# The last expert's rows of a mixture-of-experts layer: two bounded indirect writes to the outputs in place of an accumulate and a final copy

## The chip, the cores and the metric

One core of one Trainium2 chip runs the whole program. The metric is the device time of one execution in microseconds (us), the median of several runs. Engines are named as in the profile: PE is TensorE's matmul, PEld its weight load, DVE is VectorE, ACT is ScalarE, POOL is GpSimd and SP is SyncE; a "q" behind a name is the engine's sequencer.

## What is computed

One inference step of a two-layer encoder on 256 prompt tokens and 64 sample tokens (T = 320 rows of D = 1024 in float32). The last sub-layer is a mixture of experts: a router gives each token the two best of 8 experts, and the gated outputs are added to the residual stream. Cut to what matters:

```python
def swiglu(h, w1, w3, w2):
    return (jax.nn.silu(h @ w1) * (h @ w3)) @ w2

def moe_swiglu(h, router, w1, w3, w2):
    logits = (h @ router).astype(F32)
    top_v, top_i = lax.top_k(logits, TOP_K)
    gates = jax.nn.softmax(top_v, axis=-1)
    gate_full = jnp.sum(jax.nn.one_hot(top_i, N_EXPERTS, dtype=F32) * gates[..., None], axis=-2)
    out = jnp.zeros(h.shape, F32)
    for e in range(N_EXPERTS):
        out = out + gate_full[..., e:e + 1] * swiglu(h, w1[e], w3[e], w2[e]).astype(F32)
    return out
```

The results go to `y_prompt` (256 rows) and `y_sample` (64 rows).

## The kernel before

The program is written engine by engine: each engine's instructions stand in its own block in the order in which it runs them, and counted semaphores join them. Everything up to the router fills about the first half of the span; from there the kernel runs one pass per expert.

**Slots.** POOL scatters each token's normed row into a DRAM table `slots`, 128 slots per expert, and beside it into `marks` one row of four numbers: the token's row number, its gate, and twice the root of its norm. Slots that get no token keep a row number of T or more, into spare rows of `total`. `total` (T + 128 rows in DRAM) starts as the residual stream and collects the sums.

**A pass** (`moe_pass`, one on each engine) has 33 parts of weights of 1 MB. SP loads a part into one of 11 ring buffers, as two DMAs of 512 KB (`load_part`, L696 and L701), as soon as the part that was 11 before it has been split. ACT rounds the part to a high half (L1955), DVE makes the low half (L2618), and PE multiplies with both in three terms: `moe_up` (L1462, and L1466 for the narrow last group) and `moe_down` (L1480). The down part of a pass adds into two PSUM banks `Y`, one for each half of the 1024 columns. PE's order is written out by `PARTS`; the last part of a pass is the down part of the sixth group.

**Ends of a pass.** When the last down part is through, ACT scales half 0 of the rows by the gate into `ysb` (`output_0`, L1985) and DVE half 1 (`output_1`, L2676). POOL's `move_slots(i)` issues the loads of the next pass's rows (`load_slots`, L868) and roots (`load_root`, L874), waits for both halves of `ysb`, adds them to their rows of `total` by an indirect transfer that accumulates in DRAM (L885), waits for its landing and loads the next marks (`load_marks`, L871):

```python
            pool.indirect_dma_start(total, bass.IndirectOffsetOnAxis(mark_sel[:, 0:1].bitcast(I32), 0), ysb, None,
                                    compute_op=ALU.add).then_inc(sg("y_stored"), 16)
            pool.wait_ge(sg("y_stored"), 16 * i + 16)
            load_marks(i + 1)
```

**The end.** After eight passes POOL reads `flag` (the fullest expert's count, L902). If it is over 128, sixteen further passes run (L903); else POOL raises `y_final`, and SP copies `total` to the two outputs (L719, L720) and waits for both.

Of the kernel before, what the change touches and what calls it, by code (L numbers as in the profile page):

```python
# [36 lines left out]
P = 128  # L37
D = 1024
KC = D // P
TP = 256  # L40
# [22 lines left out]
C_NONE = C_TOK + 3  # L63
NCONST = C_NONE + PASSES + 1

# [6 lines left out]
def constants():  # L72

    c = np.zeros((P, NCONST), np.float32)
    r = np.arange(P)
    c[:, C_ID:C_ID + P] = np.eye(P)
    c[:, C_UT:C_UT + P] = r[:, None] < r[None, :]
    c[:, C_TRIL:C_TRIL + P] = r[:, None] <= r[None, :]
    c[:, C_IOTA:C_IOTA + P] = r[None, :]
    s, t = np.arange(CH)[:, None], np.arange(CH)[None, :]  # L80
    for n, b in enumerate(LEVELS):
        m = (s // (2 * b) == t // (2 * b)) & (s % (2 * b) < b) & (t % (2 * b) >= b)
        c[:CH, C_LEV + n * CH:C_LEV + (n + 1) * CH] = m
# [10 lines left out]
    c[:, C_NONE:] = T + (r[:, None] * (PASSES + 1) + np.arange(PASSES + 1)[None, :]) % P  # L94
    return c


def build(nc, a):
# [54 lines left out]
    x_root = stat[:, 8:14]  # L153
    mark_none = split(take(4 * (PASSES + 1)), PASSES + 1)
    routr = split(take(KC * E), KC)
# [145 lines left out]
    maxload = take(1)  # L301
    mark = take(24).rearrange("p (b k c) -> p b k c", b=3, k=2)
    mark_sel = take(2)
    rsel = take(2)
    onehot = split(take(3 * P), 3)
    assert top[0] <= ARENA, top[0]
    top[0] = x_region
    ysb = take(D)
# [12 lines left out]
    slots = nc.dram_tensor("slots", [(PASSES + 1) * P, D], F32, kind="Internal").ap()  # L321
    marks = nc.dram_tensor("marks", [(PASSES + 1) * P, 4], F32, kind="Internal").ap()
    total = nc.dram_tensor("total", [T + P, D], F32, kind="Internal").ap()
# [294 lines left out]
    def _(sp):  # L618
# [95 lines left out]
        with sp.If(overloaded > P):  # L714
            for r in (1, 2):
                with sp.Fori(0, E) as e:
                    load_expert(e, e + E * r)
        sp.wait_ge(sg("y_final"), 1)
        sp.dma_start(a["y_prompt"][0], total[0:TP]).then_inc(sg("y_written"), 16)  # L719
        sp.dma_start(a["y_sample"][0], total[TP:T]).then_inc(sg("y_written"), 16)  # L720
        sp.wait_ge(sg("y_written"), 32)


    @block.gpsimd
    def _(pool):
# [8 lines left out]
        pool.wait_ge(bank_full[use[("norm", 0)][0]], use[("norm", 0)][1] + 1)  # L734
        pool.memset(X[0], 1.0).then_inc(sg("scan_mask"), 1)
        pool.wait_ge(sg("scan_mask"), 1)
        pool.memset(X[0].rearrange("p (c t) -> p c t", t=CH)[:, :, 0:1], 0.0).then_inc(sg("scan_mask"), 1)

# [70 lines left out]
        for b, (t0, n) in enumerate(BLOCKS):  # L809
# [14 lines left out]
        pool.tensor_copy(mark_none[:, :, 0].bitcast(I32), const[:, C_NONE:C_NONE + PASSES + 1]).then_inc(sg("zeros_set"), 1)  # L824
        pool.wait_ge(sg("zeros_set"), 3)
        pool.dma_start(marks.rearrange("(p i) c -> p (i c)", p=P), mark_none.rearrange("p i c -> p (i c)")) \
            .then_inc(sg("marks_cleared"), 16)
        pool.wait_ge(sg("marks_cleared"), 16)

# [19 lines left out]
        pool.memset(hnat[TS:P, 2], 0.0).then_inc(sg("zeros_set"), 1)  # L849
        pool.wait_ge(sg("zeros_set"), 4)  # L850
        sum_squares(5)

        pool.wait_ge(sg("rows_ready"), 1)
        pool.wait_ge(sg("mark_ready"), 5)
        for b, (t0, n) in enumerate(BLOCKS):
            for k in range(2):
# [13 lines left out]
        def load_marks(i):  # L870
            pool.dma_start(mark_sel, marks[bass.ds(i * P, P), 0:2]).then_inc(sg("mark_loaded"), 16)  # L871

        def load_root(i):
            pool.dma_start(rsel, marks[bass.ds(i * P, P), 2:4]).then_inc(sg("root_loaded"), 16)  # L874

        def move_slots(i):
# [4 lines left out]
            load_root(i + 1)  # L881
            for half in range(2):
                pool.wait_ge(sg(f"ysb_ready{half}"), i + 2)
# [13 lines left out]
        pool.wait_ge(sg("scattered"), 96)  # L897
        pool.wait_ge(sg("total_set"), 64)
        with pool.Fori(0, E) as i:
            move_slots(i)  # L900
        pool.wait_ge(sg("flag_ready"), 1)
        overloaded = pool.value_load(flag[0:1, 0:1])  # L902
        with pool.If(overloaded > P):  # L903
            with pool.Fori(E, PASSES) as i:
                move_slots(i)
        pool.sem_inc(sg("y_final"), 1)


    @block.tensor
    def _(pe):  # L910
# [503 lines left out]
        def gather_first():  # L1414
# [6 lines left out]
            pe.wait_ge(sg("zeros_set"), 4)  # L1421
            pe.wait_ge(sg("xg_low"), 1)
# [47 lines left out]
        def moe_down(i, u, g, t):  # L1470
# [3 lines left out]
            if g == 0 and t == 0:  # L1474
                pe.wait_ge(sg("ysb_ready0"), i + 1)
                pe.wait_ge(sg("ysb_ready1"), i + 1)
            for c in range(2):
                for n, (x, r) in enumerate(TERMS):
                    for half in range(2):
                        ins = mm(Y[half], hidT[x][:, 2 * t + c], split(part[u % 3][r], 2)[:, c, half * 512:(half + 1) * 512],  # L1480
                                 start=g == 0 and t == 0 and c == 0 and n == 0, stop=g == 5 and c == 1 and n == 2,
                                 skip_group_check=True)
            ins.then_inc(sg("part_used"), 1)

# [34 lines left out]
    def _(act):  # L1519
# [488 lines left out]

        def moe_last(i):
            for u in range(NP - 3, NP):  # L2010
                after_part(i, u)

# [9 lines left out]
        with act.Fori(1, E) as i:  # L2022
            moe_pass(i)
        moe_last(E - 1)
        act.wait_ge(sg("flag_ready"), 1)
# [15 lines left out]
    def _(dve):  # L2041
# [130 lines left out]
        inputs(0)  # L2172
        dve.wait_ge(sg("scan_mask"), 2)
        link(V.tensor_tensor_scan(G, X[0], X[1], 0.0, ALU.mult, ALU.add))
# [478 lines left out]
        for k in range(2):  # L2653
            V.tensor_copy(mark[:, :, k, 0].bitcast(I32), tok).then_inc(sg("mark_ready"), 1)
            V.tensor_copy(mark[:, :, k, 2], rnat[:, 0:3])
            V.tensor_copy(mark[:, :, k, 3], rnat[:, 0:3]).then_inc(sg("mark_ready"), 1)
        V.tensor_copy(mark[:, :, 0, 1], gsel[:, 2])
# [41 lines left out]

        def moe_last(i):  # L2700
            for u in range(NP - 3, NP):
                after_part(i, u)

        low(0, 2)
        moe_pass(0, first=True)
        with dve.Fori(1, E) as i:
            moe_pass(i)
        moe_last(E - 1)
        overloaded = dve.value_load(flag[0:1, 0:1])
# [39 lines left out]
```

## Time and profile before

| what | us |
|---|---|
| median of 3 runs | 1577.28 |
| lowest and highest of them | 1574.32 and 1579.51 |
| span of the profiled execution, first to last instruction | 1574.9 |
| TensorE busy in it | 1502.0 |

The profiled execution's own time is read as its span; the page shows no other. All starts below count from the beginning of that span. A row of the chain says when a piece of the work that ended last began, how long it took and on which engine and line it lay; "issue" there is time in which the engine waited for nothing that the profile shows. The time of a DMA is from its issue to its landing.

### The profile page before, as it was taken

What the parts mean: (1) busy time and instruction counts of PE and PEld (TensorE: products, weight loads), DVE (VectorE), ACT (ScalarE), POOL (GpSimd) and SP (SyncE); (2) the same over time, 40 slices, a digit from 0 to 9 for tenths busy, and PEclk for the clock granted to TensorE, in tenths of its full rate; (3) what the DMA queues carried; (4) which work ended last, traced back from release to release, by engine and by line L of the source; (5) the groups of instructions that cost most, each with busy time, mean ns of one, the idle gap of its engine ahead of it and who ended that gap; (6) DMA issues with size and microseconds to landing.
All of it is one profiled execution on the core that took longest, in us unless ns stands there. A gap on an engine that the chain in (4) does not pass through costs nothing.

```text
span 1574.9 us, 22031 instructions
## 1 busy us (share of the span) xinstructions
PE 1502.0 (95%) x7900; PEld 1247.7 (79%) x7900; DVE 1071.9 (68%) x1031; ACT 882.1 (56%) x977; POOL 153.4 (10%) x160
## 2 busy tenths in 40 slices
PE   6999999899999999999999999999999999999995
PEld 6996657799999954578878888888888888888884
DVE  5667323654544425645478888888898888888884
ACT  4453122553342233445477777777777777777773
POOL 2022002020000011101152000100001010000100
PEclk8999999999999999999999999999999999999998
DMA  9432332255554388301099999999999999999991
GB/s 296 148 108 88 134 104 108 54 159 152 141 133 145 113 289 258 117 2 53 17 388 402 387 384 390 382 388 381 395 388 384 391 382 388 393 383 388 382 345 48
DMA packets 240977, 393.13 MB, mean 250 GB/s; under 512 B 11524, under 2 KB 110551, under 8 KB 240887
## 3 DMA queue, kind: packets, MB, share of 16 engines
q1 hardware_dynamic: 234214, 372.32, 66.2%
q0 software_dynamic: 6448, 19.73, 4.2%
q8 instruction: 33, 0.54, 0.1%
q10 hardware_dynamic: 256, 0.34, 0.1%
q14 instruction: 26, 0.21, 0.0%
HBM read 367.38 MB, written 26.28 MB: 250 GB/s over the span
## 4 chain that ended last, share of the span: by engine, by line
PE 80%; DVE 4%; ACT 3%; issue 2%; DMA 2%; SPq 0%; DVEq 0%; POOL 0%; POOLq 0%; ACTq 0%
PE bank L1462 27%; PE bank L1480 14%; PE bank L1235 10%; PE bank L957 5%; PE bank L1256 4%; PE bank L1063 4%; PE bank L1269 3%; PE bank L1466 3%; PE bank L942 2%; PE bank L933 2%; ACT part L1955 1%; PE bank L1490 1%; DMA view<-in_moe_w 1%; PE bank L1169 1%; PE bank L1319 1%
## 5 line engine op out<-in xcount | busy, mean ns | idle before, releaser
L2618 DVE TENSOR_TENSOR part<-view,part 128x2048 fp32r<-128x2048 f32 x264 | 604.5, 2291 | 87.5 <-ACT part L1955 87.1
L1955 ACT ACTIVATE part<-view 128x2048 fp32r<-128x2048 f32 x264 | 506.5, 1919 | 134.3 <-PE bank L1462 77.2
L1462 PE MATMUL bank<-part,xg 128*128 128x512 f32 x1920 | 451.9, 392 | 2.5 <-ACT view L1592 2.1
L1462 PEld LDWEIGHTS bank<-part,xg 128*128 128x128 f32 x1920 | 359.0, 188 | 77.3 <-issue 2.2
L1480 PE MATMUL bank<-part,hidT 128*128 128x512 f32 x1056 | 248.1, 390 | 6.8 <-DVE hidT L2669 6.8
L1480 PEld LDWEIGHTS bank<-part,hidT 128*128 128x128 f32 x1056 | 197.5, 188 | 49.3 <-DVE part L2618 8.3
L1235 PE MATMUL bank<-hT,ffn_w 128*128 128x320 f32 x1056 | 155.5, 309 | 2.6 <-DVE view L2096 2.6
L1235 PEld LDWEIGHTS bank<-hT,ffn_w 128*128 128x128 f32 x1056 | 155.0, 188 | 3.1 <-DVE view L2096 2.9
L957 PE MATMUL bank<-h,e_tile 128*128 128x320 f32 x576 | 87.9, 314 | 9.8 <-DVE e_tile L2063 9.8
L957 PEld LDWEIGHTS bank<-h,e_tile 128*128 128x128 f32 x576 | 86.1, 191 | 11.0 <-DVE e_tile L2063 11.0
L1256 PE MATMUL bank<-gT,ffn_w 128*128 128x320 f32 x528 | 77.6, 309 | 0.0
L1256 PEld LDWEIGHTS bank<-gT,ffn_w 128*128 128x128 f32 x528 | 77.5, 188 | 0.0
L802 POOL TENSOR_TENSOR view<-view 128x320 f32<-128x320 f32 x35 | 34.1, 974 | 393.2 <-ACT view L1559 392.5
L2314 DVE TENSOR_TENSOR ffn_w<-view,ffn_w 128x2048 fp32r<-128x2048 f32 x22 | 50.4, 2292 | 31.8 <-ACT ffn_w L1802 31.8
L1269 PE MATMUL bank<-view,view 128*128 128x512 f32 (+1 forms) x144 | 66.3, 599 | 1.4 <-DMA view<-in_attn_w_in 1.4
L1802 ACT ACTIVATE ffn_w<-view 128x2048 fp32r<-128x2048 f32 x22 | 42.1, 1914 | 36.7 <-PE bank L1235 36.7
L933 PE MATMUL bank<-view,view 128*128 128x128 f32 (+4 forms) x346 | 45.0, 276 | 17.6 <-DVE view L2356 5.5
L933 PEld LDWEIGHTS bank<-view,view 128*128 128x128 f32 (+4 forms) x346 | 36.6, 132 | 31.4 <-issue 10.0
L1063 PE MATMUL bank<-view,view 128*128 128x512 f32 x128 | 59.7, 616 | 1.3 <-DVE view L2231 1.3
L1979 ACT ACTIVATE hidT<-bank 128x512 fp32r<-128x512 f32 (+1 forms) x48 | 27.1, 564 | 58.0 <-PE bank L1490 58.0
L874 POOL DMA_DIRECT2D view<-marks x8 | 4.3, 537 | 545.9 <-DVE view L2663 545.9
L2063 DVE TENSOR_TENSOR e_tile<-view,e_tile 128x1024 fp32r<-128x1024 f32 x24 | 31.1, 1295 | 34.5 <-ACT e_tile L1539 34.5
(313 smaller groups left out, 1591.6 us busy)
## 6 DMA issues: line engine op xcount, KB each, us to landing
view<-in_moe_w SPq DMA_DIRECT2D x528, 512.0 KB, 11.5
view<-in_ffn_w SPq DMA_DIRECT2D x44, 512.0 KB, 5.2
slots<-view SPq DMA_DIRECT2D x5, 2560.0 KB, 21.2
view<-in_even_w_in SPq DMA_DIRECT2D x6, 2048.0 KB, 10.5
view<-in_ffn_w SPq DMA_DIRECT2D x8, 1408.0 KB, 6.3
view<-in_attn_w_in SPq DMA_DIRECT2D x3, 2048.0 KB, 7.9
view<-in_xattn_w_k SPq DMA_DIRECT2D x2, 2048.0 KB, 10.2
view<-in_xattn_w_v SPq DMA_DIRECT2D x2, 2048.0 KB, 8.6
```

Source lines behind the costliest of these rows:

```text
L933: ins = nc.tensor.transpose(out[0:n, at:at + rows], x, ident[0:rows, 0:rows])
L957: ins = mm(out[:, 0:T], w[j][:, k], rhs, start=k == 0 and n == 0, stop=k == kc - 1 and n == 2)
L1063: ins = mm(out, hT[:, k, c * P:(c + 1) * P], w[:, k], start=k == 0, stop=k == KC - 1)
L1235: ins = mm(bank[2 * s + w][:, 0:T], w_parts[s][y][:, at:at + P], hT_parts[x][:, k], start=k == 0 and n == 0, stop=k == KC - 1 and n == 2)
L1256: ins = mm(bank[4 + 2 * q + t][:, 0:T], w_parts[t][y][:, k * P:(k + 1) * P], gT[x][:, 11 * s + k], start=s == 0 and k == 0 and n == 0, sto ...
L1269: ins = mm(out[0:n, :], hT[:, k, t0:t0 + n], w[:, k], start=k == 0, stop=k == KC - 1)
L1462: ins = mm(H[g][w], xg[x][:, at], part[u % 3][r][:, (2 * c + w) * 512:(2 * c + w + 1) * 512], start=begin and n == 0, stop=done and n == 2)
L1466: ins = mm(bank[7], xg[x][:, at], part[u % 3][r][:, c * 512:(c + 1) * 512], start=begin and n == 0, stop=done and n == 2)
L1480: ins = mm(Y[half], hidT[x][:, 2 * t + c], split(part[u % 3][r], 2)[:, c, half * 512:(half + 1) * 512], start=g == 0 and t == 0 and c == 0 ...
L1955: A(part[u % 3][0], RAW[u % DEEP], ACT.Copy).then_inc(sg("split_hi"), 1)
L2314: V.tensor_tensor(w_parts[s][1], W13[s], w_parts[s][0].bitcast(F32), ALU.subtract).then_inc(sg("w13_low"), 1)
L2618: V.tensor_tensor(part[u % 3][1], RAW[u % DEEP], part[u % 3][0].bitcast(F32), ALU.subtract).then_inc(sg("split_lo"), 1)
```

## The change

- The last pass (i = 7) no longer adds into `total`. After pass 6 POOL copies `total` to the outputs (`copy_total`), fetches the 128 rows of `total` that belong to the last expert's slots into SBUF (`rows_so_far`), and then issues the loads of `next_slots(7)`.
- DVE computes `last_rows` = Y x gate + `rows_so_far` for both halves (`final_rows`), half 0 as soon as its six matmuls are through (`y_half`). For that, `moe_down` runs the halves outermost.
- POOL reads the flag ahead of its wait for `last_rows`, and in the Else of the If writes `last_rows` by two indirect transfers: to `y_prompt` with row numbers bounded by 255, and to `y_sample` with a second column of row numbers (`C_SAMPLE`) bounded by 63. Rows out of bounds are skipped.
- `marks` has five columns in place of four, for that second row number. The wait for the cleared marks moves to where they are first written, and a few semaphores are merged. SP's end is removed.

```diff
-    marks = nc.dram_tensor("marks", [(PASSES + 1) * P, 4], F32, kind="Internal").ap()
+    marks = nc.dram_tensor("marks", [(PASSES + 1) * P, 5], F32, kind="Internal").ap()
...
-        sp.wait_ge(sg("y_final"), 1)
-        sp.dma_start(a["y_prompt"][0], total[0:TP]).then_inc(sg("y_written"), 16)
-        sp.dma_start(a["y_sample"][0], total[TP:T]).then_inc(sg("y_written"), 16)
-        sp.wait_ge(sg("y_written"), 32)
...
+        pool.tensor_copy(mark_none[:, :, 2].bitcast(I32), const[:, C_NONE:C_NONE + PASSES + 1]).then_inc(sg("zeros_set"), 1)
+        pool.wait_ge(sg("zeros_set"), 4)
         pool.dma_start(marks.rearrange("(p i) c -> p (i c)", p=P), mark_none.rearrange("p i c -> p (i c)")) \
-            .then_inc(sg("marks_cleared"), 16)
-        pool.wait_ge(sg("marks_cleared"), 16)
+            .then_inc(sg("total_set"), 16)
...
+        def copy_total():
+            pool.dma_start(a["y_prompt"][0], total[0:TP]).then_inc(sg("y_written"), 16)
+            pool.dma_start(a["y_sample"][0], total[TP:T]).then_inc(sg("y_written"), 16)
+
+        with pool.Fori(0, E - 1) as i:
+            next_slots(i)
+            add_rows(i)
+        copy_total()
+        pool.wait_ge(sg("mark_loaded"), 16 * E)
+        pool.indirect_dma_start(rows_so_far, None, total, bass.IndirectOffsetOnAxis(mark_sel[:, 0:1].bitcast(I32), 0)) \
+            .then_inc(sg("rows_fetched"), 16)
+        next_slots(E - 1)
         pool.wait_ge(sg("flag_ready"), 1)
         overloaded = pool.value_load(flag[0:1, 0:1])
+        pool.wait_ge(sg("y_written"), 32)
+        pool.wait_ge(sg("last_rows"), 2)
         with pool.If(overloaded > P):
+            add_rows(E - 1)
             with pool.Fori(E, PASSES) as i:
-                move_slots(i)
-        pool.sem_inc(sg("y_final"), 1)
+                next_slots(i)
+                add_rows(i)
+            copy_total()
+        with pool.Else():
+            for out, at, rows in ((a["y_prompt"][0], 0, TP), (a["y_sample"][0], 2, TS)):
+                pool.indirect_dma_start(out, bass.IndirectOffsetOnAxis(mark_sel[:, at:at + 1].bitcast(I32), 0), last_rows, None,
+                                        bounds_check=rows - 1, oob_is_err=False).then_inc(sg("y_written"), 16)
+        pool.wait_ge(sg("y_written"), 64)
...
-            for c in range(2):
-                for n, (x, r) in enumerate(TERMS):
-                    for half in range(2):
+            for half in range(2):
+                for c in range(2):
+                    for n, (x, r) in enumerate(TERMS):
...
+                if g == 5 and half == 0:
+                    ins.then_inc(sg("y_half"), 1)
...
-        moe_last(E - 1)
+        moe_last(E - 1, lambda: act.wait_ge(sg("last_rows"), 2))
...
+        def final_rows():
+
+            dve.wait_ge(sg("rows_fetched"), 16)
+            dve.wait_ge(sg("mark_loaded"), 16 * E)
+            for half in range(2):
+                dve.wait_ge(*((sg("y_half"), E), (sg("part_used"), NP * E + 3))[half])
+                at = slice(half * 512, (half + 1) * 512)
+                V.scalar_tensor_tensor(last_rows[:, at], Y[half], mark_sel[:, 1:2], rows_so_far[:, at], ALU.mult, ALU.add) \
+                    .then_inc(sg("last_rows"), 1)
...
-        moe_last(E - 1)
+        moe_last(E - 1, final_rows)
```

The order of the instructions shows the move at two places. On PE, the last down part of a pass before (bank1 and bank2 are the two halves of `Y`, hidT0 and hidT1 the high and low halves of the hidden rows, part2_0 and part2_1 those of the weights):

```order
L1480 MATMUL bank2<-part2_0_131_179,hidT0_157_205 128x512
L1480 MATMUL bank1<-part2_0_131_179,hidT1_158_206 128x512
L1480 MATMUL bank2<-part2_0_131_179,hidT1_158_206 128x512
L1480 MATMUL bank1<-part2_1_132_180,hidT0_157_205 128x512
L1480 MATMUL bank2<-part2_1_132_180,hidT0_157_205 128x512
```

and the same part now, its fourth to eighth matmul:

```order
L1503 MATMUL bank1<-part2_0_131_179,hidT0_157_205 128x512
L1503 MATMUL bank1<-part2_0_131_179,hidT1_158_206 128x512
L1503 MATMUL bank1<-part2_1_132_180,hidT0_157_205 128x512
L1503 MATMUL bank2<-part2_0_131_179,hidT0_157_205 128x512
L1503 MATMUL bank2<-part2_0_131_179,hidT1_158_206 128x512
```

The banks alternated; now six matmuls fill bank1 before the six of bank2. On POOL, the end of the program before, from the loop's accumulate on (view_153 is `ysb`, view_150 the marks; the rows of the If's body are cut off behind its first):

```order
L885 DMA total<-view_153_201,view_150_198 448x1024 [waits ysb_ready0,ysb_ready1]
L887 ISA
L871 REGISTER_ALU [waits y_stored]
L871 DMA view_150_198<-marks 128x2
L899 REGISTER_ALU
L899 COMPARE_AND_BRANCH
L902 TENSOR_LOAD flag [waits flag_ready]
L903 COMPARE_AND_BRANCH
L904 UNCONDITIONAL_BRANCH
```

and now, from the end of the loop of seven passes to the If (view_134 holds `rows_so_far` and `last_rows`):

```order
L907 COMPARE_AND_BRANCH
L904 DMA out_y_prompt<-total 16x16384
L905 DMA out_y_sample<-total 16x4096
L912 DMA view_134_182<-total,view_150_198 128x1024 [waits mark_loaded]
L869 DMA view_156_204<-slots 128x1024 [waits turned]
L875 DMA view_151_199<-marks 128x2 [waits hid_ready]
L916 TENSOR_LOAD flag [waits flag_ready]
L919 COMPARE_AND_BRANCH [waits last_rows,y_written]
```

behind it, on POOL, the rows of the If's body, and then its last row, the Else and the end:

```order
L919 UNCONDITIONAL_BRANCH
L927 DMA out_y_prompt<-view_134_182,view_150_198 256x1024
L927 DMA out_y_sample<-view_134_182,view_150_198 64x1024
L925 UNCONDITIONAL_BRANCH
L2762 UNCONDITIONAL_BRANCH [waits y_written]
```

The copies, the gather and the flag's load now stand ahead of the last wait; behind it are the branch, over 19 rows of the If's body (15 before), and the two writes.

## Rows read from the trace of the kernel before

**Rows 1.** The page's part 1: busy us (share of the span) xinstructions.
```profile
PE 1502.0 (95%) x7900; PEld 1247.7 (79%) x7900; DVE 1071.9 (68%) x1031; ACT 882.1 (56%) x977; POOL 153.4 (10%) x160
```

**Rows 2.** One pass: us, busy (count) of PE PEld DVE ACT POOL, clock, DMA.
```profile
998.40:1092.90 94.50, 93.55 (x428) 77.38 (x427) 83.95 (x49) 70.95 (x49) 4.55 (x5) 1.00 1.04 387
```

**Rows 3.** The chain that ended last, from 1500 on: start us, us, what.
```profile
1555.76 3.00 PE bank L1480 x12
...
1558.79 0.76 DVE view L2676
...
1560.36 6.44 DMA total<-view,view
```

**Rows 4.** Timeline of the tail: start us, us, engine, line, operation.
```profile
1554.42 0.54 POOL L874 DMA_DIRECT2D view<-marks  x1 [70.61 <-DVE view L2663]
...
1560.36 1.65 POOL L885 DMA_INDIRECT total<-view,view  x1 [5.40 <-DVE view L2676]
...
1568.38 0.59 SPq L719 DMA_DIRECT2D out_y_prompt<-total  x1
1569.03 0.57 SPq L720 DMA_DIRECT2D out_y_sample<-total  x1
```

**Rows 5.** DMA issues: out<-in, engine, count, KB each, median us to landing.
```profile
out_y_sample<-total SPq DMA_DIRECT2D x1, 256.0 KB, 5.1
...
out_swa_k_sample<-view POOLq DMA_DIRECT2D x1, 64.0 KB, 2.4
```

**Rows 6.** Timeline of VectorE: a small copy, and one scalar_tensor_tensor.
```profile
802.30 0.16 DVE L2655 COPY view<-view 128x3 f32<-128x3 f32 x1
...
1541.91 0.74 DVE L2663 SCALAR_TENSOR_TENSOR view<-bank,view,view 128x512 f32<-128x512 f32 x1
```

**Rows 7.** Single lines of POOL's sequencer: ns min/median/max, first and last start.
```profile
L902 POOLq TENSOR_LOAD <-flag x1: 492/492/492, 1567.6 to 1567.6; - x1
...
L903 POOLq COMPARE_BRANCH  x1: 53/53/53, 1568.2 to 1568.2; - x1
```

**Rows 8.** Timeline of POOL: start us, us, line, operation [idle before <-releaser].
```profile
556.42 6.04 POOL L802 TENSOR_TENSOR view<-view 128x320 f32<-128x320 f32 x6 [222.12 <-ACT view L1559]
...
806.72 0.99 POOL L857 DMA_INDIRECT marks<-view,view  x1 [0.30 <-issue]
...
1470.81 2.91 POOL L885 DMA_INDIRECT total<-view,view  x1 [10.35 <-DVE view L2676]
```

**Rows 9.** Landing times of lines L871 (first row) and L885 by themselves.
```profile
DMA to landing us min/median/max: 1.8/4.9/8.5
...
DMA to landing us min/median/max: 6.4/10.1/10.7
```

**Rows 10.** Last weight loads (L701; L696's landings), ACT's last split, PE's L1445.
```profile
1517.70 5.78 SPq L701 DMA_DIRECT2D view<-in_moe_w  x6
...
DMA to landing us min/median/max: 6.7/10.0/12.2
...
1549.11 1.92 ACT L1955 ACTIVATE part<-view 128x2048 fp32r<-128x2048 f32 x1 [0.36 <-PE bank L1466]
...
1554.58 1.04 PE L1445 MATMUL bank<-view,view 128*128 128x128 f32 x8
```

**Rows 11.** Waits of SP's queue, 1471 to 1530: us in total, times, longest.
```profile
SPq L696 <- DVE part L2618: 16.9, 10, 2.3
SPq L701 <- DVE part L2618: 8.9, 7, 1.7
```

**Rows 12.** Groups by line, 1500 on: busy us, mean ns of one, idle before.
```profile
L1462 PE MATMUL bank<-part,xg 128*128 128x512 f32 x114 | 26.9, 391 | 0.0
L1480 PE MATMUL bank<-part,hidT 128*128 128x512 f32 x108 | 25.4, 390 | 0.2 <-DVE hidT L2669 0.2
...
L1466 PE MATMUL bank<-part,xg 128*128 128x512 f32 x24 | 5.9, 394 | 0.0
```

**Rows 13.** Waits of POOL, from 1480 on: us in total, times, longest.
```profile
POOL view L868 <- issue: 0.6, 1, 0.6
```

More of the change, by code:

```diff
@@ L63 @@
 C_NONE = C_TOK + 3
-NCONST = C_NONE + PASSES + 1
+C_SAMPLE = C_NONE + PASSES + 1
+NCONST = C_SAMPLE + 3
 R_MIX, R_XAT, R_FFN, R_MEM, R_LNG, R_LNB, R_LB0, R_LB1, R_OUT, R_XQ = 0, 16, 32, 48, 64, 68, 72, 76, 80, 81
@@ L93, in constants @@
     c[:, C_TOK:C_TOK + 3] = r[:, None] + np.array([t0 for t0, n in BLOCKS])[None, :]
-    c[:, C_NONE:] = T + (r[:, None] * (PASSES + 1) + np.arange(PASSES + 1)[None, :]) % P
+    c[:, C_NONE:C_SAMPLE] = T + (r[:, None] * (PASSES + 1) + np.arange(PASSES + 1)[None, :]) % P
+    c[:, C_SAMPLE:] = np.stack([T + r, T + r, r], 1)
     return c
@@ L153, in build @@
     x_root = stat[:, 8:14]
-    mark_none = split(take(4 * (PASSES + 1)), PASSES + 1)
+    mark_none = split(take(5 * (PASSES + 1)), PASSES + 1)
     routr = split(take(KC * E), KC)
@@ L301, in build @@
     maxload = take(1)
-    mark = take(24).rearrange("p (b k c) -> p b k c", b=3, k=2)
-    mark_sel = take(2)
+    mark = take(30).rearrange("p (b k c) -> p b k c", b=3, k=2)
+    mark_sel = take(3)
     rsel = take(2)
@@ L306, in build @@
     assert top[0] <= ARENA, top[0]
+    rows_so_far, last_rows = xnat[:, 0], xnat[:, 1]
     top[0] = x_region
@@ L734, in _ @@
         pool.wait_ge(bank_full[use[("norm", 0)][0]], use[("norm", 0)][1] + 1)
[L735 to L737 removed]
+        pool.memset(X[0], 1.0).then_inc(sg("const_set"), 1)
+        pool.wait_ge(sg("const_set"), 7)
+        pool.memset(X[0].rearrange("p (c t) -> p c t", t=CH)[:, :, 0:1], 0.0).then_inc(sg("const_set"), 1)
         pool.dma_start(kg, a["xattn_k_norm"].partition_broadcast(P)).then_inc(sg("small_loaded"), 16)
@@ L849, in _ @@
         pool.memset(hnat[TS:P, 2], 0.0).then_inc(sg("zeros_set"), 1)
-        pool.wait_ge(sg("zeros_set"), 4)
+        pool.wait_ge(sg("zeros_set"), 5)
         sum_squares(5)
@@ L854, in _ @@
         pool.wait_ge(sg("mark_ready"), 5)
+        pool.wait_ge(sg("total_set"), 32)
         for b, (t0, n) in enumerate(BLOCKS):
@@ L870, in load_marks, with next_slots @@
         def load_marks(i):
-            pool.dma_start(mark_sel, marks[bass.ds(i * P, P), 0:2]).then_inc(sg("mark_loaded"), 16)
+            pool.dma_start(mark_sel, marks[bass.ds(i * P, P), 0:3]).then_inc(sg("mark_loaded"), 16)
         def load_root(i):
-            pool.dma_start(rsel, marks[bass.ds(i * P, P), 2:4]).then_inc(sg("root_loaded"), 16)
-        def move_slots(i):
+            pool.dma_start(rsel, marks[bass.ds(i * P, P), 3:5]).then_inc(sg("root_loaded"), 16)
+        def next_slots(i):
             pool.wait_ge(sg("turned"), 2 * i + 2)
@@ L881, in move_slots, with add_rows @@
             load_root(i + 1)
+        def add_rows(i):
             for half in range(2):
@@ L897, in _ @@
         pool.wait_ge(sg("scattered"), 96)
-        pool.wait_ge(sg("total_set"), 64)
-        with pool.Fori(0, E) as i:
-            move_slots(i)
+        pool.wait_ge(sg("total_set"), 80)
+        def copy_total():
[9 more added lines that the diff above has]
+        next_slots(E - 1)
         pool.wait_ge(sg("flag_ready"), 1)
         overloaded = pool.value_load(flag[0:1, 0:1])
+        pool.wait_ge(sg("y_written"), 32)
+        pool.wait_ge(sg("last_rows"), 2)
         with pool.If(overloaded > P):
+            add_rows(E - 1)
             with pool.Fori(E, PASSES) as i:
-                move_slots(i)
-        pool.sem_inc(sg("y_final"), 1)
+                next_slots(i)
[6 more added lines that the diff above has]
+        pool.wait_ge(sg("y_written"), 64)
     @block.tensor
@@ L1420, in gather_first @@
                     read(pe, ("hnat", b, k))
-            pe.wait_ge(sg("zeros_set"), 4)
+            pe.wait_ge(sg("zeros_set"), 5)
             pe.wait_ge(sg("xg_low"), 1)
@@ L2007, in moe_pass, with moe_last @@
                     after_part(i - 1, u - 3 + NP, (i, u))
-        def moe_last(i):
+        def moe_last(i, ahead=None):
             for u in range(NP - 3, NP):
+                if u == NP - 1 and ahead is not None:
+                    ahead()
                 after_part(i, u)
@@ L2172, in _ @@
         inputs(0)
-        dve.wait_ge(sg("scan_mask"), 2)
+        dve.wait_ge(sg("const_set"), 8)
         link(V.tensor_tensor_scan(G, X[0], X[1], 0.0, ALU.mult, ALU.add))
@@ L2654, in _ @@
             V.tensor_copy(mark[:, :, k, 0].bitcast(I32), tok).then_inc(sg("mark_ready"), 1)
-            V.tensor_copy(mark[:, :, k, 2], rnat[:, 0:3])
-            V.tensor_copy(mark[:, :, k, 3], rnat[:, 0:3]).then_inc(sg("mark_ready"), 1)
+            V.tensor_copy(mark[:, :, k, 2].bitcast(I32), const[:, C_SAMPLE:C_SAMPLE + 3])
+            V.tensor_copy(mark[:, :, k, 3], rnat[:, 0:3])
+            V.tensor_copy(mark[:, :, k, 4], rnat[:, 0:3]).then_inc(sg("mark_ready"), 1)
         V.tensor_copy(mark[:, :, 0, 1], gsel[:, 2])
@@ L2698, in moe_pass, with moe_last @@
                     after_part(i - 1, u - 3 + NP, (i, u))
-        def moe_last(i):
+        def final_rows():
[6 more added lines that the diff above has]
+                    .then_inc(sg("last_rows"), 1)
+        def moe_last(i, ahead=None):
             for u in range(NP - 3, NP):
+                if u == NP - 1 and ahead is not None:
+                    ahead()
                 after_part(i, u)
```

## Prediction

> **What bounds the kernel now.** I read the page's engine shares first, then the chain of waits from its end backwards, then the timelines of the engines that stand in it. TensorE is busy for 95% of the span [rows 1], and in a pass of the expert loop for 93.55 of 94.5 us at the full granted clock [rows 2]; ScalarE, VectorE and the DMA engines work beside it. So only two things can move the time: TensorE's stream, or the stretch after its last matmul. The chain of that stretch [rows 3] reads: the last 12 matmuls start at 1555.76 and end at 1558.76; VectorE scales half 1 of the rows until 1559.55; POOL wakes and at 1560.36 starts an indirect transfer that adds the rows to `total` in DRAM; it lands 6.44 us later, at 1566.80. POOL then loads the next marks, and from there the timeline goes on [rows 4]: SyncE starts the copy of `total` to the two outputs at 1568.38 and 1569.03; the second lands after 5.1 us [rows 5], at 1574.13; the span ends at 1574.9. That is 16.1 us behind the last matmul in which only DMA works, and the change rebuilds just this.
>
> **Sum for the new tail**, in the profiled execution's own clock. The old order's events up to 1558.76 stay.
> 1. VectorE multiplies and adds half 1 with one scalar_tensor_tensor. Such an operation from a bank, 128x512, took 0.74 us [rows 6]; the old scaling 0.75. With the same 0.03 of wake: 1559.53. Half 0 is done by then: its matmuls end six matmuls earlier (half of 3.00 us), and 0.74 fits into 1.5.
> 2. POOL wakes: 0.81 us between VectorE's end and the old transfer [rows 3]. The flag's load, 0.49 us [rows 7], now stands ahead of the wait, behind a load issued at 1554.42 [rows 4], so it is hidden. The branch that is taken to the Else costs what the taken branch of the old If cost, 0.05 [rows 7]; I allow 0.10 with the step to the next instruction. First transfer starts at 1560.44.
> 3. Two indirect transfers are generated one after the other. Durations of one range from 0.99 (early scatter, second of its series) over 1.65 (the old one in the quiet tail) to 2.9 (the same under weight traffic) [rows 4, 8]; gap 0.30. I take the quiet one, same place and same 128 indices: 1.65 + 0.30 + 1.65 = 3.60, to 1564.04. No row has an index bound.
> 4. Landing after generation. The old transfer needed 6.44 - 1.65 = 4.8 us, but it adds in DRAM, up to 512 KB. The new ones only write, and the second carries at most the 64 sample rows; nearest is the plain store of 64 rows to `out_swa_k_sample`, 2.4 us from issue [rows 5], some 0.54 of it the issue, as of the load in rows 4: 1.9. The shortest, a load of marks, is 1.8 - 0.54 = 1.3 [rows 9]. I take 1.9: 1565.94.
> 5. From the last landing to the span's end, as before, 1574.9 - 1574.13 = 0.77: **1566.7**.
>
> Gain 1574.9 - 1566.7 = 8.2 us. Ends: with 0.99 per transfer and 1.3 for landing the gain is 8.2 + 1.3 + 0.6 = 10.1; with 2.9 and 4.8 it is 8.2 - 2.5 - 2.9 = 2.8. The 1574.9 of the profile lies 2.4 below the median of the three runs, 1577.28, which scatter by +2.2 and -3.0; I take the gain off the median: **1569.1**.
>
> **What is added ahead of the tail.** Each is costed at nothing, with its cover.
> - *Copy and fetch in the last pass.* POOL's queue issues the two copies (1.31 MB) and the gather of 128 rows (0.52 MB) once pass 6's transfer of 1470.81 has landed, at most 10.7 us later, so by 1482 [rows 8, 9]. At the 387 GB/s of a pass [rows 2] that is 4.7 us of DMA; at the worst, by the old tail's 5.75 us from first issue to last landing of the copies plus 1.4, it is 7.1. Cover: the last weights are issued by 1523.48 and land within 12.2 us, at 1535.7 [rows 10]; ScalarE splits the last part at 1549.11 [rows 10]. 13.4 us are free. SyncE waits for a free buffer there 17 times [rows 11], so the ring of 11 is full; the same view shows no such wait from 905 to 1282, where the loads still catch up. The copy's landing and the gather's are wanted at 1559, 70 us later. The load of the next slots is now queued behind the copies, the marks and the gather, and is read by the transposes at 1554.58 [rows 10], over 50 us later.
> - *Half outermost in the down matmuls.* 1056 matmuls, same count, other order: six in a row into one bank instead of alternating. `L1466` puts all twelve into one bank and `L1462` three: 394 and 391 ns against 390 [rows 12]. Zero; at 4 ns each the bound would be 4.2 us lost.
> - *VectorE's waits.* The in-order engine waits for the fetched rows, the marks and half 0; behind it stand half 1 and one scaling of `ysb` that nobody reads in the Else. ScalarE waits for `last_rows` with only such a scaling behind it.
> - *Marks with five columns.* POOL makes one more cast of 25 columns, ahead of 222 us in which it is idle until 556 [rows 8]; the removed wait for the cleared marks stood in the same idle time. VectorE has two more 3-column copies of 0.16 us [rows 6] before the marks are scattered, which are first read in bulk a pass later. If that cover did not hold: 0.3 us.
> - The semaphores that are merged move no instruction.
>
> **A rule against the change.** The old branch over 15 instruction rows ran on at once [rows 7]; the new one jumps 19. By the rows, step 2 stays as it is. The Trainium skill (Runtime: NRT & Kernel Launch, Instruction fetch mechanics) says that a taken branch whose target is outside the fetched two pages has to wait for a fetch. By it the sum would be B's, below; no row here shows such a wait behind a forward jump of POOL.
>
> **Rivals.**
> - *B, the jump to the Else waits for code.* POOL's longest wait named "issue", behind the branch of its loop, is 0.6 us [rows 13]: 1569.1 + 0.6 = 1569.7. Against: rows 7; for: the body is longer. By a fetch of one 16 KiB block at the fit on DMA: Bandwidth & Descriptors, Anatomy of one DMA, in the Trainium skill, my estimate would be 2.0 us.
> - *C, writing costs what adding cost.* Both transfers take 2.9 and the last lands 4.8 later: gain 2.8, **1574.5**. For: bounds have to be tested, and only one quiet duration exists; against: the quiet one was 1.65, with adding.
> - *D, the last pass becomes bound by DMA.* If the loads have not caught up by 1482, the 4.7 us go into TensorE's stream: 8.2 - 4.7 = 3.5 gained, **1573.8**. For: from 905 to 1282 no buffer wait shows, so the margin is thin and an execution that catches up later has none; against: 17 waits here [rows 11]. The Trainium skill (DMA: Bandwidth & Descriptors, Specifications) gives about 358 GB/s of HBM per core; by that the 34.6 MB of a pass would need 96.7 us (estimate), over the 94.5 shown, and D would be the forecast. The rows show 387 [rows 2]; the measurement decides.
> - *E, slower: bounded generation in series.* If a bound makes POOL work index by index, each transfer could last as long as the longest from issue to landing of an indirect one, 10.7 us [rows 9]: 1560.44 + 21.4 + 0.77 = 1582.6, which is 7.7 more: **1585.0**. It decides from 13.7 us for both (the 5.5 of steps 3 and 4 plus the gain) against 6.44 for the old one. Nothing in the profile speaks for it.
> - That the change does not do what it says: only if the If were taken; the trace has eight passes, so it is not, and the chance is left in E.
>
> **Chances.** Forecast 0.64, B 0.08, C 0.10, D 0.12, E 0.06. About 0.3% (4.7 us) is what a measurement of this kernel can tell from no change. The forecast and B gain over that: faster 0.72. C and D stay under it: same 0.22. E: slower 0.06. Range: the best gain of 10.1 gives 1567.2, less 2.7 for half the scatter of the runs: 1564.5. On the other side C's 1574.5 and D's 1573.8 are held with 1.5 for scatter: 1576.0, a part of that scatter, since C already joins two bounds. Left out are E, and C and D together.
>
> **What would show it.** After the last matmul: one operation of VectorE of 0.75, two indirect transfers of about 1.65 each starting 0.9 us after it, the end 8 us behind the last matmul (before 16.1). TensorE's last matmul near 1558.8, with no wait for a landing in the last pass (D), the down matmuls at 390 ns (order). POOL idle between branch and transfer over 0.3 us would be B; transfers of 2.9 or more, C or E.

## The result, and the profile after

| | us |
|---|---|
| before, median of 22 runs | 1578.29 (1574.32 to 1582.28) |
| changed kernel, median of 22 runs | 1575.39 (1571.04 to 1581.29) |
| ratio, 95% interval | 0.9977 (0.9968 to 0.9986) |
| profiled execution of the changed kernel: span, its own time | 1574.6, 1576.33 |

By the ratio the change gains 0.23%, 3.6 us (2.2 to 5.0); the medians differ by 2.9 us. 8.2 were forecast. The chain that ended last in the changed kernel (start us, us, what):

```profile
1558.26 3.02 PE bank L1503 x12
...
1561.30 0.76 DVE view L2735
...
1562.15 0.05 POOLq L919
1562.21 0.12 issue
1562.33 0.03 POOLq L927
1562.36 0.56 issue
...
1563.15 1.02 POOL out_y_prompt L927
1564.17 0.30 issue
1564.48 1.00 POOL out_y_sample L927
```

The view of line L927 gives the landing of its two transfers:

```profile
DMA to landing us min/median/max: 3.2/3.3/3.3
```

The last matmul ends at 1561.28 and the second transfer lands at 1564.48 + 3.2 = 1567.7, only 6.4 us later; the prediction had 7.2. Yet the span ends at 1574.6. What fills the 6.9 us behind the landing is no work that the page counts. It stands in the view of the program's last line (engine, operation, ns min/median/max, first and last start), here of the changed kernel:

```profile
L2762 SPq DRAIN  x1: 45/45/45, 1535.2 to 1535.2; - x1
...
L2762 DVEq DRAIN  x1: 52/52/52, 1565.2 to 1565.2; - x1
...
L2762 POOLq COMPARE_BRANCH  x1: 38/38/38, 1567.7 to 1567.7; - x1
L2762 POOLq DRAIN  x1: 6517/6517/6517, 1567.9 to 1567.9; - x1
L2762 SPq EVENT_SEMAPHORE  x1: 17/17/17, 1574.6 to 1574.6; - x1
```

and of the kernel before:

```profile
L2722 POOLq DRAIN  x1: 6269/6269/6269, 1568.4 to 1568.4; - x1
L2722 SPq COMPARE_BRANCH  x1: 43/43/43, 1574.1 to 1574.1; - x1
L2722 SPq DRAIN  x1: 13/13/13, 1574.3 to 1574.3; - x1
```

Each engine runs a drain at its program's end. On four engines it takes 13 to 69 ns; on GpSimd it takes over 6 us. Before, GpSimd got to it at 1568.4, when SyncE began the copies, so its end (1574.7) fell 0.6 us behind the copies' last landing: two things of equal length side by side, and the chain of waits names only one. In the changed kernel GpSimd is the engine that waits for the last landing; its drain starts behind that and nothing covers it. Tail from the last matmul to the span's end: 16.1 us before, 13.3 now.

Ahead of the tail the loop is as it was (stretch, us, busy and count of PE PEld DVE ACT POOL, clock, DMA, GB/s): first the changed kernel, the expert loop and the stretch from pass 6's accumulate to the last matmul,

```profile
804.50:1561.30 756.80, 749.55 (x3408) 618.50 (x3408) 668.54 (x399) 562.83 (x380) 65.36 (x49) 1.00 1.01 376
1473.33:1561.28 87.95, 87.78 (x401) 72.27 (x399) 75.20 (x43) 61.43 (x41) 8.22 (x7) 1.00 0.76 284
```

then that same stretch before:

```profile
1470.81:1558.76 87.95, 87.79 (x401) 72.27 (x399) 74.48 (x42) 61.42 (x41) 4.55 (x4) 1.00 0.72 263
```

87.95 us both times, with the copies and the fetch in it (21 GB/s more). The last matmul stands 2.5 us later than before, but the loop's first matmul came 4.0 us later already (804.8 against 800.8). Over all the profiles of this document that start lies between 795.7 and 810.3 us, with a granted clock of 0.96 to 0.98 from 160 to 800 us; in the three profiles with the kernel before and its variants it lies at 800.8 to 801.5, in the middle. So tails are compared from the last matmul on.

### The profile page after: what moved, and what is told of

Its sections match the earlier page's. It is cut to its first block, busy times and chain, and to the rows that moved or that the text cites. A ratio compares the mean times of both kernels' runs of the same rounds, so it can differ in the third digit from the quotient of the medians.

```text
span 1574.6 us, 22026 instructions
## 1 busy us (share of the span) xinstructions
PE 1507.1 (96%) x7900; PEld 1250.5 (79%) x7900; DVE 1073.4 (68%) x1035; ACT 882.0 (56%) x977; POOL 158.0 (10%) x164
## 3 DMA queue, kind: packets, MB, share of 16 engines
q0 software_dynamic: 6768, 21.38, 4.3%
## 4 chain that ended last, share of the span: by engine, by line
PE 79%; DVE 4%; ACT 3%; issue 2%; DMA 2%; SPq 1%; POOL 0%; DVEq 0%; POOLq 0%; ACTq 0%
PE bank L1485 26%; PE bank L1503 13%; PE bank L1258 10%; PE bank L980 5%; PE bank L1279 4%; PE bank L1086 4%; PE bank L1292 3%; PE bank L1489 3%; PE bank L965 2%; PE bank L956 2%; DMA view<-in_moe_w 1%; ACT part L1980 1%; PE bank L1515 1%; PE bank L1192 1%; PE bank L1342 1%
```

## The experiments

All times and ratios are against the kernel before, run on the same chip; "tail" is from the end of the last matmul to the span's end in the profile.

| kernel | ratio (95%) | tail us | GpSimd's last drain, ns |
|---|---|---|---|
| before | 1 | 16.1 | 6269 |
| the change | 0.9977 (0.9968 to 0.9986) | 13.3 | 6517 |
| before, no final copy | 0.9990 (0.9978 to 1.0003) | 16.1 | 6269 |
| change, SyncE waits | 0.9945 (0.9930 to 0.9960) | 10.9 | 8538 |
| change, early drain | 0.9920 (0.9902 to 0.9939) | 7.2 | 309 |
| change, SyncE writes | 0.9920 (0.9904 to 0.9935) | 7.0 | 6351 |
| change, ten drains | one run, 1571.8 us | 7.6 | 699 |
| before, early drain | 0.9992 (0.9978 to 1.0005) | 15.4 | 1184 |
| early drain, no copy | 0.9934 (0.9910 to 0.9957) | 7.3 | 305 |
| early drain, SyncE waits, wait behind the branch | 0.9931 (0.9909 to 0.9953) | 7.0 | 4870 |
| change, forty more loads | 0.9984 (0.9973 to 0.9996) | 14.8 | 7987 |
| early drain, old order | one run, 1570.1 us | 7.9 | 309 |

**1. Is it the drain or the copy that ended the kernel before?** In the kernel before, SyncE's copies go:

```
         sp.wait_ge(sg("y_final"), 1)
-        sp.dma_start(a["y_prompt"][0], total[0:TP]).then_inc(sg("y_written"), 16)
-        sp.dma_start(a["y_sample"][0], total[TP:T]).then_inc(sg("y_written"), 16)
-        sp.wait_ge(sg("y_written"), 32)
```

> The kernel before, with SyncE's two copies of total to the outputs and its wait for them left out (so y_prompt and y_sample are not written). Theory T1 (GpSimd's drain at the end of its program takes about 6.3 us from where GpSimd gets there, and sets the end of both kernels): GpSimd still reaches its drain 9.6 us after the last matmul, so from the last matmul to the span's end it stays about 16.0 us (16.1 before), and the time does not change by more than 0.4 us. Rival, the reading of the prediction (the chain through the copy sets the end, GpSimd's drain costs nothing by itself): with the copy gone the end follows about 0.5 us behind GpSimd's last instruction, a tail of about 10.3 us, 5.8 us less, ratio 0.9963.

The tail stayed at 16.1 us and the ratio's interval holds 1. GpSimd's drain alone sets the end (last line's view):

```profile
L2719 POOLq DRAIN  x1: 6269/6269/6269, 1567.8 to 1567.8; - x1
L2719 SPq DRAIN  x1: 13/13/13, 1568.0 to 1568.0; - x1
```

SyncE was through at 1568.0, and the span ended at 1574.3. The reading by which the landing sets the end is out.

**2. Does the drain follow from where GpSimd gets to it, or from the last landing?** In the changed kernel the wait for the writes moves:

```
+        sp.wait_ge(sg("y_written"), 64)        (at the end of SyncE's program)
-        pool.wait_ge(sg("y_written"), 64)
```

> The changed kernel with the last wait for the writes (y_written at 64) taken from GpSimd and put at the end of SyncE's program. T1 (a drain of about 6.5 us from where GpSimd gets to it): the drain starts right behind the second indirect generation, 2.3 us earlier, beside the landing, and the tail from last matmul to the end goes from 13.3 to about 11.0 us; ratio to before about 0.9963. Rival T2 (the drain ends a fixed 6.7 us after the last transfer of GpSimd has landed): the tail stays at 13.3 us, the drain's record is 8.8 us long, ratio about 0.9977 as for the change itself.

Tail 10.9, the first theory. The drain's record is long because it opens while the first transfer is being generated, with the second still to come; the timeline of GpSimd and the last line's view:

```profile
1563.07 1.00 POOL L928 DMA_INDIRECT out_y_sample<-view,view  x1 [0.30 <-issue]
```

```profile
L2762 POOLq DRAIN  x1: 8538/8538/8538, 1562.1 to 1562.1; - x1
...
L2762 SPq COMPARE_BRANCH  x1: 43/43/43, 1566.3 to 1566.3; - x1
```

From the generation's end (1564.07) to the drain's end (1570.6) it is 6.5 us again, and SyncE saw the landing at 1566.3, in the middle of it.

**3. Can it be paid earlier?** In the changed kernel, behind the last load of rows:

```
         pool.wait_ge(sg("turned"), 2 * E)
         load_slots(E)
+        pool.drain()
         pool.wait_ge(sg("hid_ready"), 6 * E + 3)
         load_root(E)
```

The four lines around the drain are those of `next_slots(E - 1)`, written out.

> The changed kernel with one more drain of GpSimd in the last pass, behind the load of the next rows (some 60 us before the end). T1 (a drain costs 6.3 to 6.5 us whenever GpSimd gets to one after much work): the added drain is hidden in the pass, the one at the end is 6.5 us again, tail 13.3 us. Rival T3 (the drain works off what the software transfers have left behind since the program's start, so an earlier one takes that over): the added drain takes over 6 us, that at the end under 1 us, and the tail falls to about 7.4 us, ratio about 0.994.

The rival won, against what I held. The early drain's own line, and then the last line's:

```profile
L916 POOLq DRAIN  x1: 14221/14221/14221, 1487.8 to 1487.8; - x1
```

```profile
L2766 POOLq DRAIN  x1: 309/309/309, 1566.0 to 1566.0; - x1
```

The early one is 14.2 us long (it opens while the fetch is being generated and has transfers in flight), and lies in 64 us in which GpSimd only waits. The one at the end is 0.31. The tail is 7.2 us, against 7.9 in the prediction's sum. So the drain works off something that has gathered since the last one, and it is not a price of ending.

**4. Without GpSimd in the tail.** The two indirect writes and GpSimd's wait for the rows go, and SyncE writes the rows as they lie, so they don't go to their tokens' places:

```
+        sp.wait_ge(sg("y_written"), 32)
+        sp.wait_ge(sg("last_rows"), 2)
+        sp.dma_start(a["y_prompt"][0, 0:P], last_rows).then_inc(sg("memn_loaded"), 16)
+        sp.dma_start(a["y_sample"][0], last_rows[0:TS]).then_inc(sg("memn_loaded"), 16)
+        sp.wait_ge(sg("memn_loaded"), 48)
```

> The changed kernel with GpSimd's part behind the last matmul left out: no branch for the two indirect writes and no wait for the last rows there; SyncE waits for them and writes the 128 rows to the first 128 rows of y_prompt and 64 of them to y_sample as they lie (so the rows don't go to their tokens' places). T1: GpSimd reaches its drain before the last matmul, the drain is hidden, and the end is set by SyncE: 0.8 of DVE, about 0.7 to issue, 2.4 to 5.1 to land, 0.8 to the end, a tail of 4.7 to 7.4 us, ratio about 0.993. Rival T4 (whichever engine ends last has 6 us behind its last transfer): a tail of 10 to 13 us, ratio about 0.997.

```profile
L2760 POOLq DRAIN  x1: 6351/6351/6351, 1562.9 to 1562.9; - x1
...
L2760 SPq COMPARE_BRANCH  x1: 43/43/43, 1573.6 to 1573.6; - x1
L2760 SPq DRAIN  x1: 13/13/13, 1573.7 to 1573.7; - x1
```

GpSimd's drain is over at 1569.2, hidden, and SyncE's is 13 ns; SyncE's second write lands 5.3 us after its issue:

```profile
DMA to landing us min/median/max: 5.3/5.3/5.3
```

Tail 7.0, inside the first theory's bounds; the price belongs to GpSimd, not to whoever ends last. It also shows that the two indirect writes cost next to nothing against plain ones, once the drain is out of the way (7.2 against 7.0).

**5. What has gathered?** Drains at nine more places of the changed kernel: ahead of the first indirect transfer, ahead of the loop, and in each pass behind the accumulate's landing:

```
             pool.wait_ge(sg("y_stored"), 16 * i + 16)
-            load_marks(i + 1)
             pool.sem_inc(sg("ysb_free"), 1)
+            pool.drain()
+            load_marks(i + 1)
```

> The changed kernel with a drain of GpSimd at nine more places: ahead of its first indirect transfer (behind its arithmetic and some 36 plain transfers), ahead of the expert loop (13 indirect and 3 plain transfers later), and in each of seven passes where its accumulate has landed (4 transfers later each). In the run before, a drain in the last pass left 0.31 us for the one at the end. T3a (the drain works off what each transfer of GpSimd has left, in all 6.3 us for about 65 of them): about 3 to 3.5 us at the first place, 1 to 2 at the second, 0.3 to 0.6 in each pass, 0.3 to 0.6 at the end. T3b (the work is there once, whatever was done before it): 6.3 us at the first place, 0.3 or less at the second, in each pass and at the end. T3c (indirect transfers alone leave it): under 0.3 us at the first place, 3 to 4 at the second, 0.2 to 0.5 in each pass. Under each of them the tail is near 7.4 us.

Views of the four lines:

```profile
L853 POOLq DRAIN  x1: 3276/3276/3276, 790.1 to 790.1; - x1
...
L905 POOLq DRAIN  x1: 1368/1368/1368, 847.3 to 847.3; - x1
...
L894 POOLq DRAIN  x7: 298/377/377, 918.7 to 1485.3; - x7
...
L2765 POOLq DRAIN  x1: 699/699/699, 1569.2 to 1569.2; - x1
```

It has the form of T3a: some at each place, by what was issued in between, and no single lump (T3b) nor a price on indirect transfers alone (T3c). Only the last, 0.70 us, lies above T3a's bounds. The first stands behind 0.9 us of arithmetic that was still running, so 2.4 us of it are its own.

**6. By transfers or by packets?** Forty more small loads in the last pass, and no early drain:

```
         load_slots(E)
+        for j in range(40):
+            pool.dma_start(xnat[:, 2, 4 * j:4 * j + 3], marks[0:P, 0:3]).then_inc(sg("marked"), 16)
+        pool.wait_ge(sg("marked"), 96 + 16 * 40)
```

> The changed kernel with forty more small loads on GpSimd's queue in the last pass (1.5 KB of marks each, to a tile that nothing reads), all landed some 30 us before the end, and no early drain. Theory T3a, now with a size: the drain at the end of before (76 transfers of GpSimd) took 6.269 us and that of the changed kernel (79) 6.517 us, so 0.0825 us for each; with 119 transfers it takes 9.8 us, the tail goes from 13.3 to 16.6 us, and the time from the change's 0.9977 to about 0.9998. Rival T3d (the backlog is one of bytes or of packets, which these small loads hardly add to, or has a ceiling): the drain stays at 6.5 to 7.0 us, tail 13.3 to 13.8 us.

Both expectations missed. The drain grew, to 7.99 us, but by 1.47 and not by 3.3:

```profile
L2768 POOLq DRAIN  x1: 7987/7987/7987, 1566.5 to 1566.5; - x1
```

A price of 0.0825 us for each transfer does not hold. What does is the count of packets on GpSimd's queue, which the page's part 3 (packets, MB, share) and the DMA view of a stretch give. Before, the change, SyncE writes, forty more loads:

```profile
q0 software_dynamic: 6448, 19.73, 4.2%
```
```profile
q0 software_dynamic: 6768, 21.38, 4.3%
```
```profile
q0 software_dynamic: 6480, 21.07, 4.2%
```
```profile
q0 software_dynamic: 8048, 21.45, 4.4%
```

and with ten drains, one pass (1380 to 1480) and the stretch ahead of the loop's drain (792 to 847); then behind the early drain of experiment 3:

```profile
q0 software_dynamic: 352, 1.05, 4.0%
...
q0 software_dynamic: 1328, 3.95, 17.9%
```
```profile
q0 software_dynamic: 320, 0.32, 1.4%
```

| packets since the last drain | drain, ns | ns for each |
|---|---|---|
| 320 (ten drains, first pass) | 298 | 0.93 |
| 320 | 309 | 0.97 |
| 352 | 377 | 1.07 |
| 704 (ten drains, 1485.7 to the end) | 699 | 0.99 |
| 1328 | 1368 | 1.03 |
| 2304 (ten drains, 0 to 790) | 2380, without the arithmetic ahead of it | 1.03 |
| 6448 | 6269 | 0.97 |
| 6480 | 6351 | 0.98 |
| 6768 | 6517 | 0.96 |
| 8048 | 7987 | 0.99 |

About 1 ns for each packet over a factor of 25, with 0.3 MB or 21 MB behind them (the forty loads added 1280 packets and 0.07 MB). The count was made after these runs, and no kernel tests it by itself; what the engine does with each packet the trace does not show.

A drain that opens with transfers in flight can be longer than that. The closing drain of experiment 7 took 1.18 us and ended at 1568.4, with the landing of the last marks (issued at 1566.36, 1.8 us to land). The early drain of experiment 3, behind 6448 packets, ended 11.1 us after the last generation (1490.9) and 3.1 us after the last landing (1498.9), where 1 ns for each packet gives 6.4. Why it is so long stays open; there it is hidden.

**7. The same edit in the kernel before.** A drain at the start of its last pass, which is written out behind the loop:

```
-        with pool.Fori(0, E) as i:
+        with pool.Fori(0, E - 1) as i:
             move_slots(i)
+        pool.wait_ge(sg("turned"), 2 * E)
+        pool.drain()
+        move_slots(E - 1)
```

> The kernel before, with its last pass written out behind the loop and a drain of GpSimd at that pass's start. Theory (GpSimd's 6.3 us drain and SyncE's copy lie side by side at the end, and each hides the other: taking the copy alone away moved the end from 16.1 to 16.0 us): the drain at the end falls to about 0.3 us, the end comes from the copy's landing instead, 0.4 us sooner, a tail of 15.6 us, and the time is the same within the interval, ratio about 0.9997. Rival (the drain is the only thing at the end): the tail falls by 5.9 us to 10.2 us, ratio 0.9963.

```profile
L2725 POOLq DRAIN  x1: 1184/1184/1184, 1567.2 to 1567.2; - x1
L2725 SPq COMPARE_BRANCH  x1: 43/43/43, 1573.0 to 1573.0; - x1
```

Tail 15.4 and no change in time that can be measured: the copy now ends last, at nearly the same place. By experiments 1 and 7 the copy and the drain each reach to nearly the same end, so taking away either alone gains next to nothing. The change took the copy out of the tail and left the drain in it.

**8. The copy in the last pass** (rival D). As experiment 3, with `total` not copied to the outputs in the last pass:

```
-        copy_total()
         pool.wait_ge(sg("mark_loaded"), 16 * E)
...
-        pool.wait_ge(sg("y_written"), 32)
         pool.wait_ge(sg("last_rows"), 2)
```

> The changed kernel with the early drain of the run before, and without the two copies of total to the outputs in the last pass (so the rows that the last expert doesn't touch are not written). Theory (copy and fetch are hidden in the last pass, as the prediction costed them): 87.9 us from the last accumulate but one to the last matmul as in both kernels, tail 7.2 us, time as with the early drain alone, ratio about 0.993. Rival D of the prediction (the last pass is held up by the copy's traffic): the pass is 1 to 5 us shorter without it, ratio 0.990 to 0.992.

```profile
1474.90:1562.85 87.95, 87.78 (x401) 72.26 (x399) 75.20 (x43) 61.42 (x41) 7.09 (x5) 1.00 0.73 268
```

87.95 us once more, as before, where neither copy nor fetch lies in the pass. Both cost nothing, as the prediction had it; D is out. The same stretch takes 87.9 us in every profile of this document.

**9. The order of the down matmuls.** As experiment 3, and:

```
-            for half in range(2):
-                for c in range(2):
-                    for n, (x, r) in enumerate(TERMS):
+            for c in range(2):
+                for n, (x, r) in enumerate(TERMS):
+                    for half in range(2):
...
-                if g == 5 and half == 0:
+                        if g == 5 and c == 1 and n == 2 and half == 0:
```

> The changed kernel with the early drain, and with the down projection's matmuls in the order of before (the two halves of the output innermost), the first half told ready at its last matmul. Theory (the prediction's step on the order): both additions of DVE then stand behind the last matmul but one, so DVE ends 1.25 to 1.5 us after the last matmul instead of 0.8, the tail is 7.7 to 7.9 us against 7.2 with the early drain alone; the down projection's matmuls take 390 ns in the mean either way. Rival (the new order costs TensorE more than it saves): their mean falls below 385 ns, and the last pass is shorter by over 0.7 us than the 87.95 us of both kernels.

```profile
1560.38 1.41 DVE L2739 SCALAR_TENSOR_TENSOR view<-bank,view,view 128x512 f32<-128x512 f32 x2 [3.06 <-PE bank L1507]
```

The last matmul ends at 1560.47; half 0's last, for which VectorE waits first, ends one matmul earlier. VectorE is done 1.3 us after it instead of 0.8, and the tail is 7.9 against 7.2, both within the bounds of the theory. The group of the down matmuls, and the stretch from pass 6's accumulate to the last matmul, with the old order:

```profile
L1507 PE MATMUL bank<-part,hidT 128*128 128x512 f32 x1056 | 248.2, 390 | 6.8 <-DVE hidT L2701 6.6
```
```profile
1472.55:1560.47 87.92, 87.77 (x401) 72.25 (x399) 74.52 (x43) 61.42 (x41) 8.12 (x7) 1.00 0.76 283
```

A matmul takes 390 ns either way [rows 12]. The new order is worth 0.7 us of tail, in one profile of each, and the last pass takes 87.9 us with either, where the rival wanted over 0.7 between them.

**10. The version that beats both.** Early drain, the last wait at SyncE's end, and GpSimd's wait for the rows inside the Else:

```
-        pool.wait_ge(sg("last_rows"), 2)
         with pool.If(overloaded > P):
...
         with pool.Else():
+            pool.wait_ge(sg("last_rows"), 2)
```

> The changed kernel with the early drain, with the last wait for the writes at SyncE's end, and with GpSimd's wait for the last rows behind its branch instead of ahead of it. Theory (what is left of the tail is one chain: DVE 0.8, GpSimd's wake, branch and set-up 1.1, two generations 2.3, landing 2.2, end 0.8): the branch goes off the chain (0.15 us) and the short drain beside the landing (0.3 us), tail 6.8 us against 7.2, ratio about 0.993, the fastest by the trace but not apart from the early drain alone in the times. Rival (the drain at the end waits for the two writes itself and is then long again, as behind the early wait, where it began 2.3 us sooner and took 8.5 us): tail 9 us or more, ratio 0.995.

```profile
L2766 POOLq DRAIN  x1: 4870/4870/4870, 1561.5 to 1561.5; - x1
...
L2766 SPq COMPARE_BRANCH  x1: 43/43/43, 1566.3 to 1566.3; - x1
```

Tail 7.0, ratio 0.9931: ahead of both kernels, not apart from experiment 3. The theory had 6.8. With the branch off the chain, 0.88 us lie between VectorE's end and the first transfer (1560.34 to 1561.22) against 1.12 in experiment 3, but the second write lands 3.7 us from its start against 3.2. The rival was half right: the drain does wait for the two writes (it ends at 1566.4, with their landing), but has nothing else left, so SyncE and GpSimd end together.

One thing stays open. In three kernels (early drain, SyncE waits, SyncE writes) the measured gain is at least 9.6, 6.3 and 10.3 us by the interval's near end, where the tails account for 8.9, 5.2 and 9.1. The runs of before spread over 8 us in that series; I did not find a place in the traces for the rest, and build nothing on it.

## Why the prediction was wrong, point by point

The measured 1575.39 lies inside the range of 1564.5 to 1576.0, and that is luck: the upper end was set by C and D, and neither happened. Nor did the chances name the cause: the outcome "same" was given to C and D alone.

- **What bounds the kernel, what the change rebuilds:** right. TensorE's stream is untouched, and all that moved is behind its last matmul.
- **Step 1, VectorE:** 0.76 for half 1, with half 0 done ahead (1560.02 to 1560.77). Right, and by experiment 9 it needs the new order.
- **Step 2, POOL's wake:** 1.09 us from VectorE's end to the first transfer against 0.91. The branch took 0.05, and the Else's first instruction ran 0.12 behind it. The prediction's sign of B, over 0.3 us between branch and transfer, is there (0.95), but it doesn't tell B from the rest: in experiment 10, with the branch ahead of the wait, 0.88 us still pass from VectorE's end to the transfer, against 1.12. So the branch with all that hangs on it costs some 0.24, and B's 0.6 on top is out.
- **Step 3, generation:** 1.02 + 0.30 + 1.00 against 3.60. Mis-sized by 1.3 us to the good. I took [rows 4]'s 1.65, which adds in DRAM, for a write; the 0.99 of an early scatter [rows 8], which was the sum's lower bound, came closer. C and E are out with it.
- **Step 4, landing:** 2.2 behind the generation against 1.9.
- **Step 5 failed:** "From the last landing to the span's end, as before, 1574.9 - 1574.13 = 0.77". It measured 6.9. The 0.77 of before was no price of a landing: it was where GpSimd's drain of 6.27 us, begun with the copies, happened to end. The change put 320 packets more on GpSimd's queue and, above all, let GpSimd reach its drain last. With the drain worked off early (experiment 3) the same code has a tail of 7.2 against the 7.9 of the sum. So steps 1 to 4 hold in their total, with step 3's error to the good, and step 5 alone took the gain of tail from 8.9 to 2.8.
- **Added ahead of the tail, costed at nothing:** right for copy and fetch (experiment 8 and the stretches of 87.95) and for the order's matmul time (experiment 9). The marks of five columns were not tried alone; the loop's start, earlier and later than before in the kernels that have them, shows no cost.
- **The rule on taken branches** (the Trainium skill, Runtime: NRT & Kernel Launch, Instruction fetch mechanics), by which a taken branch out of the two fetched pages waits for a fetch: no wait for code shows behind this jump, 0.12 us in all. Whether the target, 19 rows on, had been fetched the trace does not show, so the rule is neither borne out nor refuted.

The chain of waits could not have told of step 5: it follows work and landings, and the drain stood in it neither before nor after. The last line's view of before had it. The Trainium skill (VectorE: DVE Perf Modes, The DRAIN you can't avoid) puts the drains of a program's preamble and postamble at about 12 ns, constant, on all 5 engines. SyncE's 13 before agrees with it; the 45 to 69 of the other engines and of SyncE now do not, and GpSimd's 6269 and 6517 far less. The measurement decides.

## What to carry to other kernels

An edit that makes another engine the last one to end also puts that engine's own ending on the path: list, for each engine, when its last instruction comes and what its closing drain takes, before taking "landing to end" over from the old kernel. Here GpSimd paid about 1 us per 1000 packets of its transfers at its next drain, and more where transfers were in flight; one explicit drain in a stretch in which it waits anyway, 14 us long, took that off the end. And where two things of equal length end together, removing one shows nothing: test both before trusting the chain that the profile prints.

## What the hardware showed that I had not expected

- GpSimd's closing drain: 6.27 to 7.99 us where no transfer in flight held it up, 0.31 to 1.18 with a drain before it. The drains of the table took 0.93 to 1.07 ns for each packet of GpSimd's queue since the last.
- A bounded indirect write of 128 rows took 1.00 to 1.02 us to generate and 3.2 to 3.7 us from start to landing in the quiet tail, less than the accumulate's 1.65 and 6.4.
- Two indirect writes end the kernel as soon as two plain ones from SyncE, which land after 3.3 and 5.3 us (tails of 7.2 and 7.0).
